# Attention on eight cores: a second buffer for the compact root, and weight and table loads issued at step 13 of a tile

## The chip, the cores and the metric

One Trainium2 chip, eight cores. Each core computes one batch element with the same program and its own inputs; no core talks to another. The time is device microseconds (us) of the slowest core. Before the change it is 2269.54 us, the median of three runs (2267.02 to 2564.17).

## What is computed

Two layers over 2048 latent tokens and 256 context tokens of width 1024. Of the reference, the part the change touches:

```python
def diff_attention(q1, q2, k1, k2, v, lam):
    s1 = jnp.einsum('bhqd,bhkd->bhqk', q1, k1, preferred_element_type=jnp.float32) * scale
    s2 = jnp.einsum('bhqd,bhkd->bhqk', q2, k2, preferred_element_type=jnp.float32) * scale
    p = jax.nn.softmax(s1, axis=-1) - lam * jax.nn.softmax(s2, axis=-1)
    return jnp.einsum('bhqk,bhkv->bhqv', p.astype(v.dtype), v)
...
for l in range(DEPTH):
    mod_lat = (jax.nn.silu(c) @ w_ada[l] + b_ada[l])[:, None, :]
    sh1, sc1, g1, sh2, sc2, g2 = jnp.split(mod_lat, 6, axis=-1)
    ...
    o = rms_norm(o_attn, subln_g) * (1.0 - lam_init)
    yf = fourier_mix(uf, w_fourier)
    yc = conformer_conv(uc, conv_w, conv_b, ln_g, ln_b, w_conv_out)
    y = jnp.concatenate([o, yf, yc], axis=-1) @ w_out
    x = x + g1 * y
```

## The kernel before

Each layer runs in stages on the five engines: the input projection, the attention, a mix stage (convolution norm and Fourier product), the output projection, and the FFN. Every engine has its own instruction list, written out in Python, and waits on semaphores. The change is in the attention stage alone.

**Tiles and steps.** A tile of the attention is 256 queries of two heads. A step (`S`) is 128 keys: PE writes the scores of a step into two PSUM banks (line 816), ACT takes their exponential into one of twelve SBUF buffers (L1298), PE multiplies with the values (L838) and adds up the rows (L871). A full tile has 18 steps. In layer 0 there are 18 tiles, of which tiles 1 and 10 have the context's queries and 2 steps only; layer 1 has 16 full tiles. `att_order` writes the order of all events once, and each engine's list is what it does in that order.

**End of a tile.** Some three steps into the next tile comes `TAKE`: DVE copies the product from PSUM (L1687) and takes the reciprocal of the sums (L1691), scaled by L1694. PE can't start the next tile's value product before that copy. The reciprocal exists in four rows only, so SP stores it to DRAM (L2045, `rcp<-arena`) and loads it again on all 128 partitions (L2049, `arena<-rcp`). Fourteen steps after TAKE, DVE scales with it (`SCALE`, L1646) and then joins and squares (`JOIN`, L1654, L1660). 24 steps after TAKE, PE adds the squares up (`NORM`, L879) and ACT takes the root in compact form, a logarithm into `lnb` (L1274) and an exponential into `rsc` (L1278). SP stores `rsc` (`ROOT`, L2029, `rs<-arena`), loads it on all partitions (`SPREAD`, L2035, `s_rall<-rs`), and DVE makes the tile's last product (`LAST`, L1670). `rsc` is one buffer, so L1278 waits until the root of the tile before has been stored.

**SP is one queue in order.** It waits at L2049 for the store of L2045 to land, at L2035 for the store of L2029, and everything behind it in its list waits with it.

**Work beside the tiles.** In steps 3 (`MOD`) and 11 (`MODT`) of most tiles PE multiplies one of the remaining pieces of the modulation (L663, L672); DVE copies and adds (L1433, L1448). Each piece has 2 MB in DRAM and 1 MB in SBUF, in two buffers that take turns; the load (`load_wa`, POOL, L1824) of piece n+2 stands in POOL's list at MODT of piece n and waits for that piece's matmuls. Behind the last piece stands `load_wout` (L1910), eight loads of one eighth of the output projection's weights. In layer 0 POOL does the convolution of the context tokens meanwhile, 62 taps at steps 1, 4, 8 and 13 of a tile (L1926, L1929); DVE does that of the latent tokens (L1559). SP loads the first of three Fourier tables (L2020, `arena<-dft`) ahead of TAKE in the middle tile of the layer.

Of the kernel before, what the change touches and what calls it, by code (L numbers as in the profile page):

```python
# [7 lines left out]
F32 = mybir.dt.float32  # L8
BF16 = mybir.dt.bfloat16
AF = mybir.ActivationFunctionType  # L10
# [4 lines left out]
KD = D // 128  # L15
# [137 lines left out]
NWA = 2  # L153
# [2 lines left out]
SQ_AT = {0: (5, 7)}  # L156
SUM_AT = 6
MODS = ((4, 16), (16, 24))
MOD_AT, MODT_AT = 3, 11
P2_AT = ((), (), (), (), (), (0, 1), (2, 3), (4, 5, 6, 7))  # L160
NWP = INW // 256

# [186 lines left out]
def build_program():  # L349
# [25 lines left out]
    def AV(off, shape, dt):  # L375
        esz = mybir.dt.size(dt)
        n = 1
        for d_ in shape:
            n *= d_
        assert off % 4 == 0 and off + n * esz <= ARENA, (off, shape)  # L380
        a = arena[:, off // 4:(off + n * esz + 3) // 4]
        if dt != F32:
            a = a.bitcast(dt)
        a = a[:, 0:n]
        if len(shape) == 2:
            a = a.rearrange("p (a b) -> p a b", b=shape[1])
        elif len(shape) == 3:
            a = a.rearrange("p (a b c) -> p a b c", b=shape[1], c=shape[2])
        return a
# [59 lines left out]
    Rall = AV(180224, (2, 512), F32)  # L449
    ofs = [AV(TA + 6144 + i * 2048, (2, 256), F32) for i in range(2)]  # L450
    sqb = [AV(TA + 10240 + i * 1024, (512,), BF16) for i in range(2)]
    lnb, rsc = AV(184320, (128,), F32), AV(184832, (128,), F32)
    ctaps = [AV(185344 + i * 1024, (NC,), F32) for i in range(2)]
    acc_first = [AV(65536 + c * 4096, (ACC1,), F32) for c in range(2)]
    acc_rest = [AV(MIX_O + 18432 + c * 9216 + 4096, (T - ACC1,), F32) for c in range(2)]
# [87 lines left out]
    n_spread = {}  # L543
# [584 lines left out]
    def _(e):  # L1128
# [39 lines left out]
        for l in range(DEPTH):  # L1168
# [99 lines left out]
            def att_root(tn):  # L1268
                n_t = n_tile(l, tn)
                u = ps[("ss", l, tn)]  # L1270
                w.wait_ge(u.filled, u.full)
                if n_t:
                    w.wait_ge(a_rs.sem, a_rs.after(n_t - 1))
                e.activation(out=lnb, in_=u.ap[:, 0:128], func=AF.Ln, scale=1.0 / 128, bias=epsT[:, 0:1]).then_inc(u.emptied, 1)  # L1274
                w.wait_ge(u.emptied, u.after)
                if n_spread[(l, tn)]:
                    w.wait_ge(st_rs.sem, st_rs.after(n_spread[(l, tn)] - 1))
                e.activation(out=rsc, in_=lnb, func=AF.Exp, scale=-0.5).then_inc(*a_rs.one())  # L1278

            def att_root_all(tn):  # L1280

# [533 lines left out]
    def _(e):  # L1815
# [18 lines left out]
        for l in range(DEPTH):  # L1834
# [68 lines left out]
            v = ps[("v", l, NT - 1, NCB - 1)]  # L1903
            w.wait_ge(v.filled, v.full)
            w.wait_ge(p_rope.sem, p_rope.after((l + 1) * NQ * 8 - 1))
            def load_wout():
                u = ps[("mod", MODS[l][1] - 1)]
                w.wait_ge(u.filled, u.full)
                for k in range(KD):
                    e.dma_start(out=w_out[:, k, :], in_=w_out_d[l, :, k * D:(k + 1) * D]).then_inc(*ld_wout.one())  # L1910

            def ctx_tap(i):
# [17 lines left out]

            for i in range(MODS[l][0], MODS[l][0] + NWA):
                load_wa(i)
            for what, arg in att_order(l):
                if what == "CTXTAP":
                    ctx_tap(arg)
                elif what == "MODT":
                    if arg + NWA < MODS[l][1]:
                        load_wa(arg + NWA)
                    elif arg == MODS[l][1] - 1:
                        load_wout()  # L1940


            items = CONV[l]
# [36 lines left out]
    def _(e):  # L1980
# [22 lines left out]
        for l in range(DEPTH):  # L2003
# [19 lines left out]
            for what, arg in att_order(l):  # L2023
                if what == "ROOT":
                    n_t, n_s = n_tile(l, arg), n_spread[(l, arg)]
                    w.wait_ge(a_rs.sem, a_rs.after(n_t))
                    if n_s >= 2:
                        w.wait_ge(ld_rs.sem, ld_rs.after(n_s - 2))
                    e.dma_start(out=rs_d[n_s % 2], in_=rsc[0:128:32, :]).then_inc(*st_rs.one())  # L2029
                elif what == "SPREAD":  # L2030
                    n_t, n_s = n_tile(l, arg), n_spread[(l, arg)]
                    w.wait_ge(st_rs.sem, st_rs.after(n_s))
                    if n_t:
                        w.wait_ge(d_att.sem, d_att.after(n_t - 1))
                    e.dma_start(out=rall[:], in_=rs_d[n_s % 2].rearrange("g q -> (g q)").partition_broadcast(128)).then_inc(*ld_rs.one())  # L2035
                if what == "TAKE" and arg == ATT_T[l] // 2:
                    u = ps[("S", l, arg - 1, len(att_tiles(l)[arg - 1][2]) - 1)]
                    w.wait_ge(u.filled, u.full)
                    load_dft(0)
                if what == "TAKE":  # L2040
                    n_t = n_tile(l, arg)
                    w.wait_ge(d_rcp.sem, d_rcp.after(n_t))
                    if n_t >= 2:
                        w.wait_ge(ld_rcp.sem, ld_rcp.after(n_t - 2))
                    e.dma_start(out=rcp_d[n_t % 2], in_=Rcs[n_t % 2][0:128:32, :]).then_inc(*st_rcp.one())  # L2045
                    w.wait_ge(st_rcp.sem, st_rcp.after(n_t))
                    if n_t:
                        w.wait_ge(d_scl.sem, d_scl.after(n_t - 1))
                    e.dma_start(out=Rall.rearrange("p a b -> p (a b)"), in_=rcp_d[n_t % 2].rearrange("g q -> (g q)").partition_broadcast(128)).then_inc(*ld_rcp.one())  # L2049
# [188 lines left out]
```

## Time and profile before

| | before |
|---|---|
| median of 3 runs | 2269.54 us |
| the profiled execution | 2267.4 us |
| its span, slowest core (core 6) | 2265.5 us |
| PE busy | 2101.7 us, 93% |
| DVE busy | 1338.2 us, 59% |
| ACT busy | 1044.2 us, 46% |
| POOL busy | 310.2 us, 14% |
| loads on the software queue | 73.93 MB, 18.3% of 16 engines' span |

The profile is of one execution, on its slowest core, in microseconds from the first instruction. A row of the order in time names start, duration, engine, line, operation and count; the brackets at its end give the idle time of the engine before it and what ended it. "SPq" and "POOLq" are issues of transfers; the start is that of the issue. Attention runs from 236 to 562 us (layer 0) and from 1371 to 1661 us (layer 1). PE and ACT are both nearly full there, DVE some 80% in layer 0.

### The profile page before, as it was taken

How to read it: one execution, taken by the hardware profiler on the slowest of the kernel's cores; microseconds unless marked ns; L12 is line 12 of the kernel's file. 1: busy time of each engine (PE TensorE's matmuls, PEld its weight loads, DVE VectorE, ACT ScalarE, POOL GpSimd, SP SyncE). 2: the span in 40 equal slices, each digit the busy share in tenths (PEclk: the TensorE clock that was granted, in tenths of full speed). 3: DMA queues.
4: the chain of work that ended last, by engine and by line, in shares of the span. 5: the costliest groups of instructions: out<-in, count | busy, mean ns of one | idle time of the engine just before them, and what ended most of it. 6: DMA issues, size and time to landing. Idle time of an engine off the chain costs nothing.

```text
span 2265.5 us, 42250 instructions; the slowest of 8 cores (2248.9 to 2265.5 us)
## 1 busy us (share of the span) xinstructions
PE 2101.7 (93%) x15202; PEld 984.3 (43%) x15202; DVE 1338.2 (59%) x1867; ACT 1044.2 (46%) x1401; POOL 310.2 (14%) x355
## 2 busy tenths in 40 slices
PE   3788889898899999999999999999999899999996
PEld 1334434344444545445544444444444344444442
DVE  2567878886464444444447768877755544434447
ACT  2444789897564111111135228999966511111124
POOL 1232434441200000000005430000010000000000
PEclk8999999999999999999999999999999999999998
DMA  9510344433352021120244003543136202202203
GB/s 181 129 38 24 57 100 100 115 78 81 144 142 56 1 57 27 31 42 1 42 131 124 1 1 74 110 89 96 44 112 170 47 10 56 56 1 43 42 1 149
DMA packets 31960, 158.72 MB, mean 70 GB/s; under 512 B 4880, under 2 KB 6800, under 8 KB 21392
## 3 DMA queue, kind: packets, MB, share of 16 engines
q0 software_dynamic: 14224, 73.93, 18.3%
q1 hardware_dynamic: 17536, 82.09, 10.9%
q8 instruction: 129, 2.11, 0.4%
q14 instruction: 71, 0.58, 0.1%
HBM read 211.90 MB, written 18.03 MB: 101 GB/s over the span
## 4 chain that ended last, share of the span: by engine, by line
PE 72%; DVE 8%; DMA 7%; issue 5%; ACT 4%; POOL 3%; DVEq 0%; SPq 0%; POOLq 0%; ACTq 0%
PE ps L1080 27%; PE ps L1100 14%; PE ps L838 10%; PE ps L816 5%; PE ps L1057 3%; PE ps L871 3%; PE ps L716 2%; DMA arena<-xT 2%; POOL arena L1882 2%; PE ps L764 2%; DMA arena<-w_in 2%; DVE arena L1538 1%; PE ps L732 1%; DVE arena L1691 1%; DMA rcp<-arena 1%
## 5 line engine op out<-in xcount | busy, mean ns | idle before, releaser
L1080 PE MATMUL ps<-arena 128*128 128x512 bf16 (+1 forms) x3168 | 659.4, 369 | 10.2 <-ACT arena L1409 10.2
L1298 ACT ACTIVATE arena<-ps 128x1024 bf16<-128x1024 f32 x580 | 550.2, 1029 | 31.7 <-PE ps L816 27.0
L1409 ACT ACTIVATE arena<-ps 128x512 f32<-128x512 f32 (+1 forms) x198 | 113.1, 573 | 771.0 <-PE ps L1080 770.8
L1080 PEld LDWEIGHTS ps<-arena 128*128 128x128 bf16 x3168 | 310.5, 98 | 350.0 <-issue 17.2
L1786 DVE TENSOR_TENSOR arena<-ps,arena 128x512 bf16<-128x512 f32 (+1 forms) x198 | 130.7, 662 | 494.2 <-PE ps L1080 473.1
L838 PE MATMUL ps<-arena 64*128 64x512 bf16 x2296 | 345.8, 384 | 17.1 <-DVE arena L1687 16.8
L1100 PE MATMUL ps<-arena 128*128 128x512 bf16 (+1 forms) x1584 | 335.2, 368 | 5.9 <-DVE arena L1804 5.9
L1559 DVE SCALAR_TENSOR_TENSOR arena<-arena,s_vT 128x496 f32<-128x496 bf16 (+2 forms) x360 | 334.8, 986 | 0.0
L1804 DVE SCALAR_TENSOR_TENSOR arena<-ps,s_modT,arena 128x512 f32<-128x512 f32 (+1 forms) x432 | 298.3, 718 | 38.3 <-PE ps L1100 13.4
L816 PE MATMUL ps<-arena 64*128 64x256 bf16 x2320 | 231.5, 274 | 23.7 <-ACT arena L1298 15.9
L1100 PEld LDWEIGHTS ps<-arena 128*128 128x128 bf16 x1584 | 154.2, 98 | 178.1 <-issue 13.3
L816 PEld LDWEIGHTS ps<-arena 64*128 64x128 bf16 x2320 | 101.9, 95 | 192.7 <-issue 140.5
L1133 ACT ACTIVATE arena<-ps 128x512 bf16<-128x512 f32 (+2 forms) x137 | 75.2, 577 | 145.2 <-PE ps L716 90.1
L838 PEld LDWEIGHTS ps<-arena 64*128 64x128 bf16 x2296 | 90.2, 94 | 105.1 <-issue 83.1
L716 PE MATMUL ps<-arena 128*128 128x512 bf16 (+1 forms) x608 | 132.7, 367 | 0.0
L1974 POOL DMA_DIRECT2D arena<-w_ffn x12 | 6.6, 547 | 909.5 <-PE ps L1100 680.6
L1057 PE MATMUL ps<-arena 128*128 128x512 bf16 (+1 forms) x576 | 119.1, 367 | 0.5 <-DVE arena L1433 0.2
L1882 POOL TENSOR_TENSOR arena<-arena 128x512 bf16<-128x512 f32 x64 | 92.8, 1453 | 171.0 <-DVE arena L1538 171.0
L1584 DVE TENSOR_TENSOR arena<-ps,s_ropec 128x512 f32<-128x512 f32 x64 | 44.3, 692 | 88.4 <-POOL arena L1882 76.9
L871 PE MATMUL ps<-arena,s_cmat 128*32 128x256 bf16 x2320 | 94.3, 278 | 0.7 <-DVE arena L1691 0.6
L1474 DVE SCALAR_TENSOR_TENSOR arena<-arena,s_gm 128x512 f32<-128x512 f32 (+1 forms) x112 | 80.1, 752 | 20.8 <-ACT arena L1147 9.9
L716 PEld LDWEIGHTS ps<-arena 128*128 128x128 bf16 x608 | 59.8, 99 | 63.5 <-issue 4.0
(129 smaller groups left out, 1683.4 us busy)
## 6 DMA issues: line engine op xcount, KB each, us to landing
arena<-w_ada POOLq DMA_DIRECT2D x24, 1024.0 KB, 9.7
arena<-w_ffn POOLq DMA_DIRECT2D x24, 1024.0 KB, 16.0
arena<-rcp SPq DMA_DIRECT2D x34, 512.0 KB, 3.9
arena<-xT SPq DMA_DIRECT2D x7, 2048.0 KB, 16.5
arena<-w_in POOLq DMA_DIRECT2D x18, 512.0 KB, 14.2
arena<-w_ffn POOLq DMA_DIRECT2D x12, 768.0 KB, 10.2
arena<-dft SPq DMA_DIRECT2D x6, 1453.5 KB, 10.0
xs<-arena SPq DMA_DIRECT2D x4, 2048.0 KB, 7.5
```

Source lines behind the costliest of these rows:

```text
L716: ins = e.matmul(u.ap[:, 0:W], lhsT=w_inp[ch // 2][:, k, ch % 2 * 128:(ch % 2 + 1) * 128], rhs=hT[:, k, 0:W], start=(k == 0), stop=(k == K ...
L816: ins = e.matmul(sb[:, odd, m * 256:(m + 1) * 256], lhsT=QK[r, qk_place(4 + 2 * m + p), kb * 128:(kb + 1) * 128], rhs=QK[r, qk_place(2 * m ...
L838: ins = e.matmul(ob[:, bank, :], lhsT=V[r, kb, 2 * p + bank, 0:128], rhs=E[r, bank, :], start=(ki == 0 and not second), stop=(ki == len(kb ...
L871: ins = e.matmul(u.ap[32 * g:32 * g + 32, 0:256], lhsT=ones_bf[:, 0:32], rhs=E[:, g // 2, (g % 2) * 256:(g % 2) * 256 + 256], start=(ki == ...
L1057: ins = e.matmul(u.ap[:, 0:W], lhsT=w_out[:, k, m * 128:(m + 1) * 128], rhs=mixT[:, k, t0:t0 + W], start=(k == 0), stop=(k == KD - 1))
L1080: ins = e.matmul(u.ap[:, 0:W], lhsT=wb[:, k, jj * 128:(jj + 1) * 128], rhs=h2T[:, k, t0:t0 + W], start=(k == 0), stop=(k == KD - 1))
L1100: ins = e.matmul(u.ap[:, 0:W], lhsT=w2b[:, jj, m * 128:(m + 1) * 128], rhs=ab[:, jj, 0:W], start=(jj == 0), stop=(jj == gn - 1))
L1298: e.activation(out=Ebufs[n_s % NE], in_=ps.pair(u.bank), func=AF.Exp, scale=0.125).then_inc(u.emptied, 1)
L1559: e.scalar_tensor_tensor(out=acc, in0=z, scalar=wt, in1=acc, op0=ALU.mult, op1=ALU.add).then_inc(*d_tap.one())
L1786: e.tensor_tensor(out=ab[:, jj, 0:W], in0=g.ap[:, 0:W], in1=sgs[n_up(l, gi, i, jj) % 2][:, 0:W], op=ALU.mult).then_inc(g.emptied, 1)
L1804: e.scalar_tensor_tensor(out=XR[ti][:, m, :], in0=u.ap[:, 0:W], scalar=modT[:, l, 40 + m, col:col + 1], in1=XR[ti][:, m, :], op0=ALU.mult, ...
L1882: e.tensor_tensor(out=QK[:, qk_place(ch), t0:t0 + W], in0=t1b[l][ch % 2][:, 0:W], in1=t2b[l][ch % 2][:, 0:W], op=ALU.add).then_inc(*p_rope ...
```

## The change

Three edits.

1. `lnb` and `rsc` become two buffers `rsc[0]` and `rsc[1]` in the same bytes. The logarithm is written into one of them and the exponential is taken in place. ACT waits ahead of the logarithm for the store of the root two tiles back, where it waited ahead of the exponential for that of one tile back.
2. POOL keeps a list of due loads. MODT appends one (behind the last piece it appends two, halves of the output projection's weights, four transfers each); at step 13 (`LOAD_AT`) of a tile POOL waits for the scores of that step and issues the first of the list.
3. SP issues the first Fourier table at step 13 of the same middle tile, where it stood ahead of the next TAKE and waited for a score of a tile earlier.

```diff
-MOD_AT, MODT_AT = 3, 11
+MOD_AT, MODT_AT, LOAD_AT = 3, 11, 13
...
-    lnb, rsc = AV(184320, (128,), F32), AV(184832, (128,), F32)
+    rsc = [AV(184320, (128,), F32), AV(184832, (128,), F32)]
...
-                e.activation(out=lnb, in_=u.ap[:, 0:128], func=AF.Ln, scale=1.0 / 128, bias=epsT[:, 0:1]).then_inc(u.emptied, 1)
+                n_s = n_spread[(l, tn)]
+                if n_s >= 2:
+                    w.wait_ge(st_rs.sem, st_rs.after(n_s - 2))
+                e.activation(out=rsc[n_s % 2], in_=u.ap[:, 0:128], func=AF.Ln, scale=1.0 / 128, bias=epsT[:, 0:1]).then_inc(u.emptied, 1)
                 w.wait_ge(u.emptied, u.after)
-                if n_spread[(l, tn)]:
-                    w.wait_ge(st_rs.sem, st_rs.after(n_spread[(l, tn)] - 1))
-                e.activation(out=rsc, in_=lnb, func=AF.Exp, scale=-0.5).then_inc(*a_rs.one())
+                e.activation(out=rsc[n_s % 2], in_=rsc[n_s % 2], func=AF.Exp, scale=-0.5).then_inc(*a_rs.one())
...
-            def load_wout():
+            def load_wout(ks):
                 u = ps[("mod", MODS[l][1] - 1)]
                 w.wait_ge(u.filled, u.full)
-                for k in range(KD):
+                for k in ks:
...
+            loads = []
             for what, arg in att_order(l):
                 if what == "CTXTAP":
                     ctx_tap(arg)
                 elif what == "MODT":
                     if arg + NWA < MODS[l][1]:
-                        load_wa(arg + NWA)
+                        loads.append(arg + NWA)
                     elif arg == MODS[l][1] - 1:
-                        load_wout()
+                        loads.extend([range(0, 4), range(4, KD)])
+                elif what == "S" and arg[1] == LOAD_AT and loads:
+                    u = ps[("S", l, arg[0], arg[1])]
+                    w.wait_ge(u.filled, u.full)
+                    it = loads.pop(0)
...
-                    e.dma_start(out=rs_d[n_s % 2], in_=rsc[0:128:32, :]).then_inc(*st_rs.one())
+                    e.dma_start(out=rs_d[n_s % 2], in_=rsc[n_s % 2][0:128:32, :]).then_inc(*st_rs.one())
...
-                if what == "TAKE" and arg == ATT_T[l] // 2:
-                    u = ps[("S", l, arg - 1, len(att_tiles(l)[arg - 1][2]) - 1)]
+                if what == "S" and arg[0:2] == (ATT_T[l] // 2, LOAD_AT):
+                    u = ps[("S", l, arg[0], arg[1])]
                     w.wait_ge(u.filled, u.full)
                     load_dft(0)
```

ACT's list at tile 3 of layer 0, where the roots of tiles 0 and 1 stand three exponentials apart (L1298 is the exponential of a step, L1274 and L1278 the root; `st_rs` counts stored roots). Before:

```order
L1274 ACTIVATE arena<-ps,s_epsT 128x128 [waits bank7_filled]
L1278 ACTIVATE arena<-arena 128x128 [waits bank7_emptied]
L1298 ACTIVATE arena<-ps 128x1024 [waits bank0_filled,t_sum]
L1298 ACTIVATE arena<-ps 128x1024 [waits bank2_filled]
L1298 ACTIVATE arena<-ps 128x1024 [waits bank0_filled]
L1274 ACTIVATE arena<-ps,s_epsT 128x128 [waits bank7_filled,a_rs]
L1278 ACTIVATE arena<-arena 128x128 [waits bank7_emptied,st_rs]
L1298 ACTIVATE arena<-ps 128x1024 [waits bank2_filled]
```

And now:

```order
L1277 ACTIVATE arena<-ps,s_epsT 128x128 [waits bank7_filled]
L1279 ACTIVATE arena<-arena 128x128 [waits bank7_emptied]
L1299 ACTIVATE arena<-ps 128x1024 [waits bank0_filled,t_sum]
L1299 ACTIVATE arena<-ps 128x1024 [waits bank2_filled]
L1299 ACTIVATE arena<-ps 128x1024 [waits bank0_filled]
L1277 ACTIVATE arena<-ps,s_epsT 128x128 [waits bank7_filled,a_rs]
L1279 ACTIVATE arena<-arena 128x128 [waits bank7_emptied]
L1299 ACTIVATE arena<-ps 128x1024 [waits bank2_filled]
```

No instruction moves on ACT; the wait for the stored root is gone from the second pair.

POOL's list at the end of layer 0's attention (L1926 and L1929 are one context tap, `bank7_filled` is the last modulation piece's matmul, `bank2_filled` the scores of a step). Before:

```order
L1929 TENSOR_TENSOR arena<-arena 128x256 [waits p_prod]
L1910 DMA arena<-w_out 128x1024 [waits bank7_filled]
L1910 DMA arena<-w_out 128x1024 x7
L1926 TENSOR_SCALAR arena<-arena,s_vT 128x256 [waits p_tap]
L1929 TENSOR_TENSOR arena<-arena 128x256 [waits p_prod]
L1953 TENSOR_TENSOR arena<-arena 128x512 [waits t_sum,bank5_emptied]
```

And now:

```order
L1930 TENSOR_TENSOR arena<-arena 128x256 [waits p_prod]
L1911 DMA arena<-w_out 128x1024 [waits bank2_filled,bank7_filled]
L1911 DMA arena<-w_out 128x1024 x3
L1927 TENSOR_SCALAR arena<-arena,s_vT 128x256 [waits p_tap]
L1930 TENSOR_TENSOR arena<-arena 128x256 [waits p_prod]
L1911 DMA arena<-w_out 128x1024 [waits bank2_filled]
L1911 DMA arena<-w_out 128x1024 x3
L1964 TENSOR_TENSOR arena<-arena 128x512 [waits t_sum,bank5_emptied]
```

The eight transfers stand in two halves now, each behind a step's scores, with one tap between them. The modulation loads keep their places among the taps and get the same second wait. SP's rows stand in the same order as before; only the score that the Fourier table waits for is another.

## Rows read from the trace of the kernel before

**Rows 1.** The page's first line: span, cores.
```profile
span 2265.5 us, 42250 instructions; the slowest of 8 cores (2248.9 to 2265.5 us)
```
**Rows 2.** Waits from 236 to 566 us: waiter, waited for, us, times, longest.
```profile
DVE arena L1687 <- PE ps L838: 14.5, 10, 3.3
PE ps L816 <- ACT arena L1298: 13.0, 6, 6.2
PE ps L838 <- DVE arena L1687: 12.1, 7, 4.2
DVE arena L1646 <- DMA arena<-rcp: 11.1, 6, 4.8
ACT arena L1278 <- DMA rs<-arena: 9.4, 2, 6.0
```
**Rows 3.** DVE in order of time: the copies that open TAKE.
```profile
281.43 1.22 DVE L1687 COPY arena<-ps 128x1024 f32<-128x1024 f32 x1
308.36 1.22 DVE L1687 COPY arena<-ps 128x1024 f32<-128x1024 f32 x1 [2.37 <-PE ps L838]
326.38 1.22 DVE L1687 COPY arena<-ps 128x1024 f32<-128x1024 f32 x1 [0.36 <-PE ps L838]
344.59 1.23 DVE L1687 COPY arena<-ps 128x1024 f32<-128x1024 f32 x1 [0.56 <-PE ps L838]
441.97 1.21 DVE L1687 COPY arena<-ps 128x1024 f32<-128x1024 f32 x1
467.78 1.22 DVE L1687 COPY arena<-ps 128x1024 f32<-128x1024 f32 x1 [3.28 <-PE ps L838]
521.95 1.23 DVE L1687 COPY arena<-ps 128x1024 f32<-128x1024 f32 x1 [2.43 <-PE ps L838]
543.62 1.22 DVE L1687 COPY arena<-ps 128x1024 f32<-128x1024 f32 x1
1518.10 1.23 DVE L1687 COPY arena<-ps 128x1024 f32<-128x1024 f32 x1 [2.25 <-PE ps L838]
1537.41 1.22 DVE L1687 COPY arena<-ps 128x1024 f32<-128x1024 f32 x1
```
**Rows 4.** SP's issues in order of time.
```profile
284.98 0.50 SPq L2045 DMA_DIRECT2D rcp<-arena  x1
291.00 0.31 SPq L2049 DMA_DIRECT2D arena<-rcp  x1
291.41 0.50 SPq L2029 DMA_DIRECT2D rs<-arena  x1
...
507.41 0.50 SPq L2045 DMA_DIRECT2D rcp<-arena  x1
509.15 0.32 SPq L2049 DMA_DIRECT2D arena<-rcp  x1
...
525.57 0.51 SPq L2045 DMA_DIRECT2D rcp<-arena  x1
532.27 0.32 SPq L2049 DMA_DIRECT2D arena<-rcp  x1
```
**Rows 5.** POOL in order of time, the two kinds of load.
```profile
281.35 0.60 POOL L1824 DMA_DIRECT2D arena<-w_ada  x1 [23.29 <-PE ps L663]
523.62 0.60 POOL L1910 DMA_DIRECT2D arena<-w_out  x1 [17.79 <-PE ps L663]
```
**Rows 6.** Windows: PE, PEld, DVE, ACT, POOL busy, then PE's granted clock.
```profile
297.00:301.00 4.00, 4.00 (x34) 1.96 (x34) 2.86 (x6) 2.85 (x4) 0.00 (x0) 0.50 0.21 71
545.00:549.00 4.00, 4.00 (x24) 1.80 (x26) 3.89 (x5) 1.29 (x2) 0.00 (x0) 0.50 0.02 5
```
**Rows 7.** The page's transfers: count, KB each, us to landing.
```profile
arena<-w_ada POOLq DMA_DIRECT2D x24, 1024.0 KB, 9.7
arena<-rcp SPq DMA_DIRECT2D x34, 512.0 KB, 3.9
```
**Rows 8.** DVE in order of time: two operations beside POOL's and alone.
```profile
347.59 0.83 DVE L1694 TENSOR_SCALAR arena<-arena,s_lamcol 128x256 f32<-128x256 f32 x1
506.92 0.35 DVE L1694 TENSOR_SCALAR arena<-arena,s_lamcol 128x256 f32<-128x256 f32 x1
516.64 1.22 DVE L1646 TENSOR_TENSOR arena<-arena 128x1024 f32<-128x1024 f32 x1
580.20 2.06 DVE L1646 TENSOR_TENSOR arena<-arena 128x1024 f32<-128x1024 f32 x1
```

More of the change, by code:

```diff
@@ L1937, in _ @@
                     if arg + NWA < MODS[l][1]:
-                        load_wa(arg + NWA)
+                        loads.append(arg + NWA)
                     elif arg == MODS[l][1] - 1:
-                        load_wout()
+                        loads.extend([range(0, 4), range(4, KD)])
[3 more added lines that the diff above has]
+                    it = loads.pop(0)
+                    if it in range(MODS[l][1]):
+                        load_wa(it)
+                    else:
+                        load_wout(it)
+            assert not loads
             items = CONV[l]
```

## The prediction, made before the changed kernel was run

> **What bounds the kernel now.** I read the page first, then the waits of the two attention stretches, then DVE, SP, POOL and ACT there in order of time. The page says that the slowest core spans 2265.5 us and the fastest 2248.9 [rows 1]. The change touches attention alone, 326 us of layer 0 and 290 us of layer 1. There PE and ACT feed each other step by step, and a tile takes as long as both let it: 18.2 us from TAKE to TAKE in layer 0 (326.38 to 344.59, [rows 3]). Whatever stretches such an interval goes into the span whole, since all later stages come behind the attention on the same engines.
>
> The waits name two stretchers in layer 0 [rows 2]. ACT stood 9.4 us, in two waits of which the longer is 6.0, at the exponential of the compact root until a root was stored; PE stood 13.0 us for ACT's exponentials, the longest wait 6.2. And PE stood 12.1 us for DVE's copy at TAKE, the longest 4.2; DVE came late to that copy partly because it had stood 11.1 us for the reciprocals to come back. Usually DVE is early there: it waited for PE ten times, 14.5 us in all.
>
> Four intervals show what it costs. From 281.43 to 308.36 is 26.9 us, from 441.97 to 467.78 is 25.8, from 521.95 to 543.62 is 21.7, and in layer 1 from 1518.10 to 1537.41 is 19.3 [rows 3]. The first two hold the two ACT waits. The last two hold the load of the output projection's weights.
>
> The cause in both kinds is one store. With nothing else moving, SP issues the reciprocals' store and 1.7 us later their load (507.41, 509.15). With the modulation's load issued 3.6 us ahead (281.35, [rows 5]), it takes 6.0 us (284.98, 291.00), and the root's store stands behind it until 291.41. With the weights' load issued at 523.62, it takes 6.7 us (525.57, 532.27) [rows 4].
>
> The Trainium skill (DMA: Bandwidth & Descriptors, section on queues, rings and completion order) says that a DMA engine takes turns between the queues that have work, one packet at a time. By that rule a small store would wait for about a packet, hiding the collision, and only the second buffer and part of the load's delay would be left to win, about 7 us, so 2262 us. The trace disagrees for the store, 6.0 and 6.7 against 1.7 us; it decides.
>
> **What the change does, part by part.**
>
> *Second buffer.* No instruction is added. The second root's exponential no longer waits for the first root's store. The new wait, on the store two roots back, is over long before in a normal tile (a tile is 18 us). With the loads moved, the store would be free sooner too, so either edit alone removes most of this stall, and together they count once.
>
> *Modulation loads.* Where do they go? TAKE comes about three steps into a tile, a step is about 1 us, so step 13 is 10 to 11 us after TAKE. A load takes 9.7 us to land [rows 7], so it ends 20 to 21 us after TAKE, which is 2 to 3 us after the next TAKE; the next reciprocal's store is issued 3.6 us after it (281.43 to 284.98 is 3.55). The load is out of the way by about 1 us. The reciprocals' own trip, store 1.7 and load 3.9, is over by 9 us after TAKE, before step 13. The root's trip is over by about 12 us after TAKE, while the load issued at 10 to 11 still prepares. The next use of a modulation buffer is in the tile after the next, so PE doesn't wait for it.
>
> *Term A, the interval 281.43 to 308.36.* Without the stall it should be a normal tile, 18.2 us, plus the second root's two short activations and the wait for its sum, 1.3 us as an estimate: 19.5. Gain 26.9 - 19.5 = 7.4 us. It is more than the 6.2 of the wait since after the wait PE's clock was granted at half, 1.2 instead of 2.4 GHz, for the 4 us from 297 [rows 6], and a half-speed PE does 2 us of work less. Bounds 6.2 and 8.7 (26.9 - 18.2).
>
> *Term B, 441.97 to 467.78.* The same, 25.8 - 19.5 = 6.3 us at most. But TAKE at 441.97 was late already: no bracket stands at it, so DVE came last. Its cause, the chain of three transfers of the two-step tile behind one another on SP, stays. And POOL's nine or ten taps that ran ahead of it from the modulation load of tile 9 now start ten microseconds later and lie beside DVE's busiest 10 us. Beside POOL a DVE operation takes 0.83 instead of 0.35 us, another 2.06 instead of 1.22 [rows 8]. I take 2.5 us back: gain 3.8. Bounds 1.5 and 6.3.
>
> *Term C, 521.95 to 543.62.* A tile without such a load is 18.0 to 18.2: gain 3.6. Behind it the clock was at half from 545 to 549 [rows 6], with PE busy throughout: another 2 us. Gain 5.6. Now half the load is issued 10 to 11 us after TAKE, in two tiles. Eight transfers made two of SP's transfers late, until about 17 us after their issue; half of them should be done in 9 to 10 us, as one modulation load is, so they end ahead of the next store. Bounds 3.6 and 6.
>
> *Term D, layer 1.* A normal tile there is 17.8 us; 1537.41 - 1518.10 = 19.3 leaves 1.5. Smaller lateness in earlier tiles of that layer may add 0.7, an estimate from the size of the others' remainder. Gain 2.2. In this tile the Fourier table and half the weights now start together at step 13, 1.45 MB and 1 MB in SBUF; DVE is 3 us early at the TAKE that follows it (2.25 at 1518.10), so up to 2 us of delay is covered. Bounds 0.5 and 2.2.
>
> *Fourier table in layer 0.* SP issued it behind the SPREAD of the tile, at about step 14 already, so its place hardly moves; but a modulation load now starts beside it. What covers it is DVE's work ahead of SCALE, some 8 us after the reciprocal's store. Cost zero if the two are over in 14 us, up to 3 us if not; that is inside B's lower bound.
>
> *POOL's taps in the other tiles.* They move from the stretch behind TAKE to the one ahead of the next TAKE. They slow about as much DVE work there as they free here. DVE's slack at TAKE is 0.36 to 2.4 us [rows 3], and the wait for the reciprocals goes. I take zero; bounds a gain of 3 us and a loss of 4 over some ten tiles.
>
> The Trainium skill (SBUF — State Buffer, section on who interferes with whom) says that a DVE operation with two SBUF inputs and a GpSimd operation that reads SBUF exclude each other, and the second one stands until the first is done. The rows agree in kind: 2.06 against 1.22 us. That gives the slower rival below its mechanism.
>
> **The sum.** 7.4 + 3.8 + 5.6 + 2.2 = 19.0 us. The profiled execution took 2267.4 us for a span of 2265.5, so it would take 2248.4. The median before is 2269.54, 2.1 above the profiled one, so the forecast is 2250.5 us. All cores run the same program and the slowest is only 1% above the fastest, so I give every core about the same gain; if the second slowest gained less, that costs a microsecond or two.
>
> **The rivals.**
>
> *Half the gain* (chance 0.22): the loads still reach into the next store. The margin of 1 us is thin, and a load that lands after 12 us instead of 9.7 makes the store late by 2 in every tile. Then DVE waits as it did, C and D halve (3.9 instead of 7.8), and B is lost to the taps and the Fourier table (1.5). 7.4 + 1.5 + 3.9 - 3 = 9.8, so 2260 us.
>
> *More* (0.14): the taps leave the stretch behind TAKE, where PE waits for DVE's small operations, each of some ten tiles gives 0.3 us (3 us), and B comes in full (6.3) together with half of what made TAKE at 441.97 late (2): 7.4 + 8.3 + 5.6 + 2.2 + 3 = 26.5, so 2243 us.
>
> *Slower* (0.04): POOL's taps block DVE's scaling and joining, three operations just ahead of TAKE. If each stands 0.84 us, as 2.06 less 1.22 [rows 8], and three taps' worth of DVE work as much again, DVE comes 4 us later in ten tiles of layer 0; less 1 us of slack that is 3 us per tile and 30 in all, against the 19 gained: 2280 us. It decides from 1.9 us per tile on. Against it: the taps were beside DVE's work before too, and the slack absorbed it. By the skill's rule of exclusion the stand could be as long as a whole POOL operation.
>
> *The change does nothing* (0.05): the collision is not with the software queue but with something that moves along, and the root's exponential finds another wait, as for its sum. 2267 to 2270 us. Against it speak the free store of 1.7 us in a tile without a load.
>
> **How the numbers follow.** The forecast has 0.55: 2250.5, its own range 2246 to 2255. The range of 2240 to 2261 adds most of "half" and of "more" and leaves out about 0.15. Faster or slower is said from 2% on, 45 us, about what a measurement of this kernel can tell from no change. All four stalls together are less than that, and the slower rival too unless its price per tile doubles. So within 2% has 0.97, faster 0.02, slower 0.01.
>
> **What would show it.** In the changed trace the wait of ACT's root for `rs<-arena` should be gone. The reciprocals' load should be issued 1.7 to 2.2 us behind their store in nearly every tile. The four intervals should be 19.5, 22, 18.1 and 17.9 us, and the windows at half clock behind the first and third should be gone, with the second shorter. PE's wait for DVE's copy should fall from 12.1 to some 5 us in layer 0. POOL's taps should start 10 us after TAKE, and DVE's scaling beside them may read 1.7 to 2 us. The prediction is wrong if stores stay at 6 us, if TAKE has no bracket in the normal tiles of layer 0, or if the interval behind the second two-step tile grows.

## The result, and the profile after

The ratio of the changed kernel's time to that of before is 0.9958, 95% interval 0.9942 to 0.9974: about 2259.4 us for 2268.96 (median of 6), a gain of 9.5 us where 19.0 were forecast. It is inside the range given (2240 to 2261) and outside the likeliest case's own (2246 to 2255); it is the range's upper part, there for the rival of half the gain, that holds it. It is no difference of 2%.

The time is that of the slowest of eight cores. To see small effects I also use the mean span of cores: in some executions one die (four cores) or both show a lower granted clock and run longer, so the mean takes only dies on which each core's mean granted clock is above 0.974. It has a standard error of 0.4 to 0.5 us for before and of 0.4 to 1.3 us for a variant, so a gain is known to 0.6 to 1.4 us. By this mean the changed kernel, measured a second time beside before, is at 2249.5 us and before at 2262.4, a gain of 12.9. In that group the slowest core's time, the median of two executions, is 2259.3 against 2270.5, a gain of 11. The cores of one kernel now lie further apart: the standard deviation of these spans is 4.4 us for before and 6.3 for the change. The first line of the page, for [rows 1] of before, 2248.9 to 2265.5:

```profile
span 2256.7 us, 42269 instructions; the slowest of 8 cores (2238.2 to 2256.7 us)
```

So the slowest core keeps somewhat less than the mean wins. In the profiled execution the interval A, as will be seen, is longest in the three slowest cores and in core 6.

The waits of layer 0's attention from 236 to 566 us on core 5, the slowest of this execution (before's was core 6); the columns are those of [rows 2]:

```profile
PE ps L838 <- DVE arena L1688: 16.9, 9, 4.5
DVE arena L1688 <- PE ps L838: 13.2, 9, 2.4
...
DVE arena L1671 <- DMA s_rall<-rs: 8.4, 4, 3.3
...
DVE arena L1647 <- DMA arena<-rcp: 4.6, 3, 2.1
PE ps L816 <- ACT arena L1299: 3.6, 6, 2.3
```

ACT's wait for the root's store is gone, DVE's for the reciprocals is 4.6 where core 6 of before had 11.1, and PE's for ACT 3.6 where it had 13.0. But PE's wait for DVE's copy at TAKE is 16.9 us on this core, where 12.1 was read before and some 5 forecast. Over the eight cores it is 13.2 in the mean (10.8 to 16.9) against 12.7 before: it did not fall. DVE now waits for the root's values on all partitions (L1671), 8.4 us.

The TAKEs that answer to [rows 3], DVE in order of time, same core:

```profile
284.00 1.22 DVE L1688 COPY arena<-ps 128x1024 f32<-128x1024 f32 x1
307.52 1.22 DVE L1688 COPY arena<-ps 128x1024 f32<-128x1024 f32 x1
327.20 1.22 DVE L1688 COPY arena<-ps 128x1024 f32<-128x1024 f32 x1 [0.78 <-PE ps L838]
344.99 1.22 DVE L1688 COPY arena<-ps 128x1024 f32<-128x1024 f32 x1 [0.38 <-PE ps L838]
...
441.80 1.22 DVE L1688 COPY arena<-ps 128x1024 f32<-128x1024 f32 x1
465.51 1.21 DVE L1688 COPY arena<-ps 128x1024 f32<-128x1024 f32 x1
...
521.92 1.22 DVE L1688 COPY arena<-ps 128x1024 f32<-128x1024 f32 x1 [2.41 <-PE ps L838]
539.71 1.23 DVE L1688 COPY arena<-ps 128x1024 f32<-128x1024 f32 x1 [0.66 <-PE ps L838]
...
1510.43 1.23 DVE L1688 COPY arena<-ps 128x1024 f32<-128x1024 f32 x1 [2.25 <-PE ps L838]
1528.38 1.22 DVE L1688 COPY arena<-ps 128x1024 f32<-128x1024 f32 x1 [2.41 <-PE ps L838]
```

A to D are the intervals of the prediction's terms. Here A is 23.5 us, and the tile behind it 19.7; B is 23.7; C is 17.8; D 17.9 (1528.38 ends it). No bracket stands at 307.52: DVE was the late one, as at 465.51. Means over the eight cores of the two profiled executions, in us:

| interval | before | after | gain | forecast |
|---|---|---|---|---|
| A | 25.5 | 22.7 | 2.8 | 7.4 |
| the tile behind A | 18.0 | 19.4 | -1.4 | 0 |
| B | 24.1 | 21.6 | 2.5 | 3.8 |
| around B: the two-step tile and one full tile ahead, one behind | 41.4 | 42.7 | -1.3 | 0 |
| C and the last tile | 40.6 | 34.2 | 6.4 | 5.6 |
| layer 0, first to last TAKE | 299.5 | 289.7 | 9.8 | 16.8 |
| layer 1, first to last TAKE | 269.9 | 267.6 | 2.3 | 2.2 |

What happens in A on core 5. PE in order of time, the matmul that waits for TAKE:

```profile
308.89 1.47 PE L838 MATMUL ps<-arena 64*128 64x512 bf16 x6 [4.51 <-DVE arena L1688]
```

DVE in order of time, from its wait up to the TAKE at 307.52:

```profile
297.60 1.06 DVE L1671 SCALAR_TENSOR_TENSOR arena<-arena,s_gcol,s_rall 128x512 bf16<-128x512 f32 x1 [3.29 <-DMA s_rall<-rs]
298.58 6.23 DVE L1560 SCALAR_TENSOR_TENSOR arena<-arena,s_vT 128x528 f32<-128x528 bf16 x6
304.74 1.21 DVE L1647 TENSOR_TENSOR arena<-arena 128x1024 f32<-128x1024 f32 x1
306.12 0.69 DVE L1655 TENSOR_TENSOR arena<-arena 128x512 f32<-128x512 f32 x1 [0.17 <-DVE arena L1647]
306.92 0.69 DVE L1661 TENSOR_TENSOR arena<-arena 128x512 bf16<-128x512 f32 x1
```

SP's issues ahead of that, the reciprocals' and the root's trip:

```profile
287.48 0.50 SPq L2056 DMA_DIRECT2D rcp<-arena  x1
289.17 0.31 SPq L2060 DMA_DIRECT2D arena<-rcp  x1
289.58 0.50 SPq L2040 DMA_DIRECT2D rs<-arena  x1
292.43 0.32 SPq L2046 DMA_DIRECT2D s_rall<-rs  x1
```

POOL's load of the tile, in order of time:

```profile
296.11 0.61 POOL L1825 DMA_DIRECT2D arena<-w_ada  x1 [35.43 <-PE ps L816]
```

The window behind the TAKE: its length, busy PE, PEld, DVE, ACT, POOL, the granted clock, the transfers' share, GB/s:

```profile
308.00:312.00 4.00, 3.11 (x18) 1.47 (x20) 3.89 (x6) 1.02 (x1) 0.00 (x0) 0.50 0.00 0
```

The reciprocals' store takes 1.7 us again (287.48 to 289.17; [rows 4] had 6.0), so that collision is gone. Over all tiles and cores its median is 1.7 us where before had 5.3. But the root's spread, issued at 292.43, lets DVE go only at 297.60. It is not this core's own load that holds it. The transfers from 292 to 297 us, by queue, count, MB and share of 16 engines:

```profile
q1 hardware_dynamic: 147, 0.27, 36.3%
q8 instruction: 1, 0.02, 1.1%
```

The load goes by the software queue, q0, and its first packet moves at 297.4, when the spread's have ended.

Then six taps of the convolution take 6.23 us, with POOL's context taps beside them (they start behind the load, at 296.75); alone six take 4.16. SCALE, JOIN and TAKE come behind them in DVE's order. PE stands 4.51 us, and its clock is granted at half behind that, 1.2 GHz, as in [rows 6].

### The profile page after: what moved, and what is told of

It is laid out like the page before. It is cut to its first block, busy times and chain, and to the rows that moved or that the text cites. A ratio compares the mean times of both kernels' runs of the same rounds, so it can differ in the third digit from the quotient of the medians.

```text
span 2256.7 us, 42269 instructions; the slowest of 8 cores (2238.2 to 2256.7 us)
## 1 busy us (share of the span) xinstructions
PE 2099.1 (93%) x15202; PEld 984.8 (44%) x15202; DVE 1328.4 (59%) x1867; ACT 1041.6 (46%) x1401; POOL 311.8 (14%) x355
## 3 DMA queue, kind: packets, MB, share of 16 engines
q0 software_dynamic: 14224, 73.93, 17.9%
## 4 chain that ended last, share of the span: by engine, by line
PE 76%; DVE 7%; issue 5%; ACT 4%; DMA 4%; POOL 3%; DVEq 0%; POOLq 0%; ACTq 0%; SPq 0%
PE ps L1080 27%; PE ps L1100 14%; PE ps L838 11%; PE ps L816 6%; PE ps L1057 5%; PE ps L871 3%; PE ps L716 2%; PE ps L764 2%; POOL arena L1883 2%; DMA arena<-w_in 2%; ACT arena L1299 1%; DVE arena L1539 1%; DMA arena<-xT 1%; PE ps L732 1%; DVE arena L1688 1%
## 5 line engine op out<-in xcount | busy, mean ns | idle before, releaser
L1080 PE MATMUL ps<-arena 128*128 128x512 bf16 (+1 forms) x3168 | 658.2, 368 | 10.4 <-ACT arena L1410 10.4
L838 PE MATMUL ps<-arena 64*128 64x512 bf16 x2296 | 345.2, 383 | 19.4 <-DVE arena L1688 19.3
L1560 DVE SCALAR_TENSOR_TENSOR arena<-arena,s_vT 128x496 f32<-128x496 bf16 (+2 forms) x360 | 327.0, 966 | 0.3 <-issue 0.3
L1805 DVE SCALAR_TENSOR_TENSOR arena<-ps,s_modT,arena 128x512 f32<-128x512 f32 (+1 forms) x432 | 298.3, 718 | 38.3 <-PE ps L1100 13.4
L1100 PEld LDWEIGHTS ps<-arena 128*128 128x128 bf16 x1584 | 154.2, 98 | 177.9 <-issue 13.2
L1475 DVE SCALAR_TENSOR_TENSOR arena<-arena,s_gm 128x512 f32<-128x512 f32 (+1 forms) x112 | 80.1, 752 | 20.2 <-ACT arena L1147 9.2
```

The source lines that it names most:

```text
L838: ins = e.matmul(ob[:, bank, :], lhsT=V[r, kb, 2 * p + bank, 0:128], rhs=E[r, bank, :], start=(ki == 0 and not second), stop=(ki == len(kb ...
L1080: ins = e.matmul(u.ap[:, 0:W], lhsT=wb[:, k, jj * 128:(jj + 1) * 128], rhs=h2T[:, k, t0:t0 + W], start=(k == 0), stop=(k == KD - 1))
L1100: ins = e.matmul(u.ap[:, 0:W], lhsT=w2b[:, jj, m * 128:(m + 1) * 128], rhs=ab[:, jj, 0:W], start=(jj == 0), stop=(jj == gn - 1))
L1560: e.scalar_tensor_tensor(out=acc, in0=z, scalar=wt, in1=acc, op0=ALU.mult, op1=ALU.add).then_inc(*d_tap.one())
L1805: e.scalar_tensor_tensor(out=XR[ti][:, m, :], in0=u.ap[:, 0:W], scalar=modT[:, l, 40 + m, col:col + 1], in1=XR[ti][:, m, :], op0=ALU.mult, ...
```

## The experiments

Each gives the mean span of the cores and, in brackets, that of before in the same group of runs, then the ratio of the slowest cores' times with its interval.

**1. The buffer alone, the loads alone.** Before with only the second buffer, and the change with the single buffer put back:

```diff
-lnb, rsc = AV(184320, (128,), F32), AV(184832, (128,), F32)
+rsc = [AV(184320, (128,), F32), AV(184832, (128,), F32)]
```

> Before, with the second buffer for the root alone; all loads stay where they were. My theory (the gain comes from the loads, and the buffer only takes away a 9.4 us sum of ScalarE waits that follows from late loads): 2263 to 2268 us, at most 5 us below before; the first interval between joins of layer 0 that holds a modulation load (25.5 us in the mean of the cores before, 22.7 after the change) stays above 24. Rival (the buffer carries the gain): 2259 to 2261 us and the interval at 22.7. Either way ScalarE waits for the root's store 0 us instead of 9.4, and no gap of TensorE's instruction issue behind the modulation's matmuls.

> After, with the single buffer for the root put back; the loads stay at step 13 and the Fourier table too. My theory (loads carry the gain): 2259 to 2263 us; ScalarE's wait for the root's store is back, but each under 2 us. Rival (the buffer carries it): 2266 to 2269. The gaps in TensorE's issue of 0.6 to 1.5 us behind the modulation's matmuls should be there as in the changed kernel, since they would come from the load's place.

The buffer alone: 2260.9 us (2260.8), ratio 0.9997, 0.9944 to 1.005. A falls from 25.5 to 23.7, a little below the 24 expected, and the tile behind it rises from 18.0 to 19.4; ACT no longer stands, and PE stands 20.5 us for all of its waits on DVE's copy in the mean instead of 13.6. The stall only changed its name. The loads alone: 2247.8 (2260.8), ratio 0.9917, 0.9885 to 0.995. That is a gain of 13.0, against 12.9 for both, known to 0.8 and 1.4 us, so the buffer adds nothing that these runs can tell. ACT's waits for the root's store are back, up to 3.0 us in a core. Whether the buffer costs something beside the moved loads stays open: without it A and the tile behind it are 21.3 and 18.2 us, less than the change's 22.7 and 19.4. POOL's load, with the taps behind it, leaves 12.5 to 12.9 us behind TAKE there in every core and DVE's six taps take 5.54 us in seven; with both edits it leaves at 12.1 in six of eight.

**2. The output projection's load alone** at step 13, in halves; the rest is before:

```diff
-                        load_wout()
+                        loads.extend([range(0, 4), range(4, KD)])
```

> Before, with only the output projection's load in two halves at step 13; modulation loads, the table and the single buffer as before. My theory: the third interval of layer 0 and its last tile give 6.3 us and layer 1's 2.2 us as in the changed kernel, so 2259 to 2262 us, all of the change's net gain, since the modulation loads' gain of 5.4 us in two intervals is taken back by 1 to 2 us in each tile around them. Rival (modulation loads carry half of the net gain): 2264 to 2266.

2250.4 (2260.8), ratio 0.9926, 0.9892 to 0.996. C reads 17.8 and the last tile 16.4 as in the changed kernel; A and B stay at 26.2 and 24.2. Layer 1 takes 266.7 us, less than the changed kernel's 267.6. So this piece carries 10.4 of the 12.9 us, and ten moved modulation loads in layer 0 and six in layer 1 together 2.5, give or take 1.5. By the slowest core's time even that isn't seen: the medians, taken as above, are 2257.4 us here, 2255.3 with all loads moved and the single buffer, and 2259.6 and 2259.3 for the change's two measurements.

**3. The loads at steps 11, 9 and 15**, and the changed kernel once more beside them. For 11 and 9 the loads are also queued earlier, at MOD instead of MODT; the Fourier table stays at 13:

```diff
-MOD_AT, MODT_AT, LOAD_AT = 3, 11, 13
+MOD_AT, MODT_AT, LOAD_AT = 3, 11, 9
```

> After, with the modulation and output-projection loads issued at step 11 of the same tile (queued when the product has read its buffer), two steps earlier; the table stays at 13. If the tail of the load at the next tile's step 3 is what makes TensorE's issue gap behind the modulation's matmuls (0.6 to 1.5 us each, 1 to 5 us in layer 0 by core), these gaps fall to nearly 0, and the time to 2254 to 2257 us, if the compact reciprocal's round trip is still clear of the load. Rival (the gaps have another cause): they stay and the time is 2258 to 2261; if a load at step 11 meets the root's round trip instead, the wait for its spread grows and the time is 2262 or more.

> The changed kernel once more, beside the others of this group. If the second buffer costs something when the loads are at step 13, as the single-buffer run suggests (spans of undisturbed cores 2247.8 us in the mean there), the cores' mean is 2249 to 2251 us here; if that was chance, 2247 to 2248.

> After, with the modulation and output-projection loads at step 9 instead of 13, so some 4.5 us earlier. The gaps in TensorE's issue began 8.0 to 9.6 us after the load's issue in the changed kernel and 9.9 to 11.2 us after it with the load at 11, at the same instructions. If they come from a load that is still moving there, they are gone with the load at 9 (it is over by then), which gives 2 us in each layer; layer 1 goes from 267.6 to 266 us between its first and last join. Rival (the place in the program makes them, whatever the load does): they stay at 0.4 to 1.5 us each. The time is 2254 to 2262: the load now meets the root's and reciprocal's trips of its own tile, which may cost what the gaps give.

> After, with the loads at step 15, some 2.2 us later. If a load still moving makes TensorE's issue gaps, they grow to 2 to 3.5 us each and come at each modulation tile, and begin 6 to 8 us after the load's issue; the time is 2264 to 2275. Rival (place alone): gaps of the same size and a time of 2257 to 2262.

| loads at step | mean span (before) | ratio | A | gaps in layer 0, layer 1 |
|---|---|---|---|---|
| before's place | 2262.4 | 1 | 25.5 | 0.1, 0.3 |
| 9 | 2258.1 (2262.4) | 1.0002 (0.998 to 1.0024) | 25.6 | 1.5, 0.2 |
| 11 | 2251.5 (2260.8) | too few executions | 22.1 | 1.1, 1.1 |
| 13, the change, measured again | 2249.5 (2262.4) | 0.9958 (the first measurement's) | 22.3 | 2.4, 1.4 |
| 15 | 2250.3 (2262.4) | 0.9947 (0.9931 to 0.9964) | 21.5 | 3.8, 1.9 |

The gaps are idle times of PE of 0.3 us and more for which the profile shows no releaser ("issue"), in us per core. Before has next to none. Here is one of the changed kernel, first PE in order of time, core 5:

```profile
505.12 0.39 PE L816 MATMUL ps<-arena 64*128 64x256 bf16 x4 [1.41 <-issue]
```

And the windows up to it, columns as in the window above:

```profile
500.00:502.00 2.00, 2.00 (x34) 1.07 (x28) 0.87 (x2) 2.00 (x4) 1.85 (x3) 1.00 1.02 213
502.00:504.00 2.00, 1.71 (x50) 0.69 (x44) 1.40 (x2) 1.82 (x3) 1.70 (x4) 1.00 0.73 152
504.00:505.00 1.00, 0.00 (x0) 0.00 (x0) 1.00 (x1) 0.27 (x1) 0.85 (x3) 1.00 0.04 8
```

PE runs dry at 503.71, right behind the modulation's 32 matmuls, with the modulation load issued at 495.76 still moving (it fills the transfers until about 503.9, and its last packet ends at 505.05). What else moved from 502.6 to 503.2 us, in the columns of the transfers above:

```profile
q0 software_dynamic: 15, 0.12, 97.7%
q8 instruction: 1, 0.02, 9.7%
```

The packet of the instruction queue has 16 KB and runs from 502.70 to 503.64; PE goes on 1.48 us behind its end. That is so at each gap: in all 36 of the changed kernel PE goes on 1.3 to 1.6 us after such a packet ended (1.2 to 1.6 in those of all the runs), while the load's last packet ends anywhere from 1.5 us before PE goes on to 1.2 after. So it is this packet that PE waits for. The gaps stand at few places of the program, most of them around the modulation's matmuls in the tiles that start with TAKE 6, 14, 21 and 22, counted from 0 over both layers.

What the load does is to make the packet late. Behind TAKE 21, in layer 1, the packet starts 3.0 to 3.6 us ahead of the modulation's matmuls with the load cut to an eighth (below), and there is no gap; with the whole load at step 13 it starts 0 to 1.2 us ahead, and each of the eight cores has one. With the load later the gaps grow, with it at 9 layer 1 has almost none, though layer 0 keeps 1.5 us. The expected size at 15 (2 to 3.5 us each) was too large, they were 0.4 to 2.6. What in the load delays the packet is not shown: the packet itself takes 0.9 to 1.2 us either way.

Step 11 was no help: the gaps are halved, not gone as expected, and the tile behind A takes 20.1 us instead of 19.2. The changed kernel's second measurement, a gain of 12.9 beside the single buffer's 13.0, gives no sign that the buffer costs anything in the mean, within the 1.5 us that the two are known to.

Step 9 lost 8 us, all in A, B and the tiles behind. Core 3 there says why, SP's issue of the spread:

```profile
290.20 0.32 SPq L2046 DMA_DIRECT2D s_rall<-rs  x1
```

And DVE's use of it:

```profile
300.77 0.75 DVE L1671 SCALAR_TENSOR_TENSOR arena<-arena,s_gcol,s_rall 128x512 bf16<-128x512 f32 x1 [8.84 <-DMA s_rall<-rs]
```

The spread took over 10 us beside a load issued 0.8 us ahead of it, at 289.40; clear of one it takes 3.2. The packet turns of the Trainium skill (DMA: Bandwidth & Descriptors, section on queues, rings and completion order) would let it pass in little more than that, as I read the rule; by this row it doesn't.

**4. What makes DVE late in A and B: POOL's taps or the load.** The taps held for their own step; the taps cut to 8 columns; the loads cut to an eighth. The last edit reaches all six moved modulation loads of layer 1 and the first six of layer 0, A's among them. The other four of layer 0 (pieces 12 to 15, which the formula takes for layer 1's) stay whole, B's among them:

```diff
+                    u = ps[("S", l, step[0], step[1])]
+                    w.wait_ge(u.filled, u.full)
                     ctx_tap(arg)
```
```diff
-                acc = acc_at(c, N, NC)
+                acc = acc_at(c, N, NC)[:, 0:8]
```
```diff
+            ks = slice(0, KD if i < MODS0 or i - MODS[l][0] < NWA else 1)
```

> After, with POOL's context taps held until the scores of their own step (1, 4, 8, 13) are there, instead of starting as soon as POOL is free. If POOL's four taps beside VectorE's own six taps (6.23 us for six against 4.16 alone) are what makes VectorE late in the two clusters with a context tile, the tile after the first cluster falls from 19.4 to 18 us and the first interval by 1 us: 2 to 3 us in all, the cores' mean 2245 to 2248. Rival (the root's spread is late, not the taps): no change, 2249 to 2251, or up to 3 us more where the held taps meet the next scaling and joining.

> After, with POOL's context taps cut to 8 of their 256 columns; the context convolution is left out for the other columns, so this prices POOL's work beside VectorE and is no candidate. If that work is what makes VectorE late in the clusters (its six taps took 6.23 us beside POOL and 4.16 alone), then more than the held taps give: the first interval 22.5 to 20 to 21, the tile after it 19.3 to 18, the mean of the cores 2243 to 2246 against 2249.5 of the changed kernel. Rival (the root's spread is late through the modulation load that it shares the transfers with): under 1 us, 2248.5 to 2250.

> After, with each later modulation load cut to an eighth (128 KB instead of 1 MB); the later pieces of the modulation are then computed from stale weights for the rest, so this prices the loads and is no candidate. If the load beside the root's trip is what leaves the first interval at 22.5 us and the eighth at 21.4 instead of 19.5 and 22 minus the rest, they fall to 20 to 21, the issue gaps vanish, and the mean of the cores is 2242 to 2246 (layer 0 from 289 to 283 us between its first and last join). If POOL's taps and VectorE's own work make the rest, the intervals stay within 0.5 us of the changed kernel's and only the gaps' 2 us per layer go: 2246 to 2248.

Taps held: 2247.1 (2262.4), ratio 0.9932, 0.9916 to 0.9948; A is 21.1 and the tile behind it 18.5. Small taps: 2241.3 (2260.2), ratio 0.9892, 0.9843 to 0.994. Small loads: 2244.9 (2260.2), ratio 0.9906, 0.9868 to 0.9945. A's parts over the eight cores (us behind its first TAKE; six taps' duration):

| | spread's values used at | second six taps | A |
|---|---|---|---|
| the change | 11.6 to 14.1 | 5.54 to 6.31 | 22.7 |
| small loads | 11.6 to 12.1 | 5.54 to 6.48 | 21.9 |
| small taps | 11.6 to 12.0 | 4.16 to 4.21 | 19.4 |

DVE of core 5 with small taps, behind its first TAKE of A at 277.6:

```profile
289.20 0.75 DVE L1671 SCALAR_TENSOR_TENSOR arena<-arena,s_gcol,s_rall 128x512 bf16<-128x512 f32 x1 [1.30 <-DMA s_rall<-rs]
289.87 4.21 DVE L1560 SCALAR_TENSOR_TENSOR arena<-arena,s_vT 128x528 f32<-128x528 bf16 x6
294.00 1.22 DVE L1647 TENSOR_TENSOR arena<-arena 128x1024 f32<-128x1024 f32 x1
296.80 1.22 DVE L1688 COPY arena<-ps 128x1024 f32<-128x1024 f32 x1
```

POOL's taps beside DVE's cost most, 6.1 us of the mean span (a gain of 19.0 against 12.9, known to 1.6). Without them all eight cores have A at 19.1 to 19.6, though PE's gaps there are larger, 4.2 us in layer 0 and 2.0 in layer 1. That the 19.0 equals the forecast is no proof of it: before paid for the taps as well (its first six of DVE's took 5.3 us beside them in A), and no run takes them out of before. The exclusion that the Trainium skill states (SBUF — State Buffer, section on who interferes with whom) agrees: 6.23 against 4.16 us for DVE's six.

The loads cost less: 2.4 us (15.3 against 12.9), which is not clear of its noise of 1.6. Most of that are the gaps. They are gone in layer 1 (0.05 us) and behind the loads that were cut in layer 0, while behind those left whole they stand as before, so layer 0 has 1.8 us of them. A fell only to 21.9 instead of the 20 to 21 expected: the sum came as expected, not its parts.

What makes the spread late in A stays open. In the changed kernel's profiled execution its values were used at 13.6 to 14.1 us behind TAKE in cores 1, 2 and 5, the slowest three, at 12.9 in core 6, and at 11.6 to 12.1 in the other four. The core's own load is not the cause, as its first packet moves 13.4 us behind TAKE or later, in each core after the last of the spread's. With small loads no core has it, but with small taps and whole loads none has either. Transfers of the other cores at the same time are a rival that no run here tests.

**5. A better version.** Two tries, both with the taps held. Each modulation load in two halves, queued at the product and issued at steps 7 and 13; and whole loads at 13 with the taps at the start of the tile, where before had them:

```diff
-MOD_AT, MODT_AT, LOAD_AT = 3, 11, 13
+MOD_AT, MODT_AT, LOAD_AT, HALF_AT = 3, 11, 13, 7
```
```diff
-CTX_TAPS_AT = (1, 4, 8, 13)
+CTX_TAPS_AT = (1, 2, 3, 4)
```

> The version that the runs so far point to: taps held as in the held-taps run, and each modulation load in two halves of 512 KB, the first at step 7 (behind the root's and reciprocal's trips), the second at step 13 (over before the next modulation matmuls). If a load still moving makes the issue gaps, none is left over 0.3 us; if the load at step 9 lost 8 us because 1 MB at once lay beside the root's trip in the first clusters, a half at step 7 costs at most half of that there. Expected: mean of the cores 2243 to 2247, time 2249 to 2254. Rival (any load in the first cluster's tile beside the root's trip costs its whole length): 2256 to 2262.

> After, with POOL's context taps placed at steps 1, 2, 3 and 4 of each tile and held until the scores of their step are there, so they run right behind the join, where before's did (between 281.99 and 288.4 us at the first context cluster of core 6), clear of VectorE's second six taps, its scaling and its joining. If their place is what the run with small taps priced (it was 8 us under the changed kernel in the mean of the cores, 2241.3 against 2249.5), this one keeps all of the computation and gets most of that: first interval 19.5 to 20.5, tile after it near 18.2, mean of the cores 2242 to 2245, time 2247 to 2251. Rival (POOL's work costs wherever it stands, through VectorE's first taps and reciprocal): 2246 to 2249 in the mean, no better than the taps held at their old steps (2247.1). Gaps in TensorE's issue stay as they are.

Halves: 2251.2 (2260.2), ratio 0.9936, 0.9898 to 0.9973. The mean is above the 2243 to 2247 expected. Layer 1 takes 266.2 us, the least of the complete kernels, but the first half meets the root's trip in A (DVE waited 5.2 us for the spread in core 1, 6.0 in core 5), and A is 23.6. Early taps: 2248.4 (2263.6), ratio 0.994, 0.9926 to 0.9953, which is the rival's range and what the held taps gave. Here DVE's second six taps are back at 4.16 us in six cores, but the spread's values come at 12.1 to 15.7 us, in core 4:

```profile
299.69 0.75 DVE L1671 SCALAR_TENSOR_TENSOR arena<-arena,s_gcol,s_rall 128x512 bf16<-128x512 f32 x1 [5.18 <-DMA s_rall<-rs]
```

The root's two trips are longer in this run: the second store is issued 9.2 to 11.6 us behind TAKE, with small taps 8.8 to 9.0. Why is open; no run tells POOL's share from that of the other cores' transfers. The best complete kernels by the mean are those with the taps held or at the start: their gains in the mean, 15.3 and 15.2 us, are 2.4 and 2.3 above the change's, known to 1.7, so neither is surely better than it.

## Why the forecast was right in kind and wrong in size

- *One store behind a load makes both kinds of stall*: right. The store is back at 1.7 us in the median and within 2.2 in 229 of 272, eight cores with 34 tiles each (the two-step tiles have 7.1 to 7.9, as in before), ACT's wait for the root is gone.
- *Either edit alone removes most of it, and they count once*: wrong for the buffer. Alone it brought nothing, since DVE and not ACT comes last once ACT is let go; the loads alone brought everything that both bring.
- *Term A, "a normal tile plus 1.3", 7.4 us*: got 2.8, and 1.4 back in the next tile. Of the 4.6 missing, 1.4 are the base: it was read on the slowest core, 26.9, where the mean has 25.5. The rest is the end, 22.7 for 19.5; the 19.5 was right as a floor, with small taps A is 19.4. The failed step is that the taps' move was priced in B only, and taken as zero elsewhere, since they would slow as much work as they free. By durations that nearly holds: DVE's first six taps fell from 5.3 to 4.16 us and its second six rose from 4.16 to 5.5 to 6.3. But the second six stand right ahead of SCALE and TAKE, and what they lose PE waits for.
- *"The root's trip is over by about 12 us, while the load still prepares"*: true for the load, whose first packet moves 13.4 us behind TAKE, but the trip took until 12.9 to 14.1 us in four of eight cores, for a reason that stays open. The window at half clock therefore stays behind A on core 5.
- *Term B, 3.8*: got 2.5, with 1.3 lost around it. The interval itself came out as forecast, 21.6 for 22.0; it was 24.1 in the mean before, not 25.8. B did not grow; the interval ahead of it, from the two-step tile's TAKE, did, from 19.5 to 20.2.
- *Terms C and D, 5.6 and 2.2*: right. 6.4 with the last tile, 2.3 for the layer. The run with this load alone gained 10.4 us of the 12.9: 6.1 in layer 0, 3.2 in layer 1. On core 5 the clock is at 1.00 from 541 to 549.
- *"PE doesn't wait for it"*: true of the data, wrong of PE. The load is still moving at the next modulation's matmuls, some 8 us after its issue, a packet of the instruction queue comes late beside it, and PE runs dry: 2.2 us in layer 0, 1.6 in layer 1. No term had it.
- *Fourier table at zero*: no sign against it; not tried by itself.
- *Every core gains the same*: not quite; the slowest gained 9.5 and, by two executions, 11, the mean 12.9, and the cores lie further apart than before.
- The rival "half the gain" gave 2260 and the kernel is there, but not by its way: it wanted the stores late and C and D halved. Its number was luck, and so is it that the range, widened for it, holds the result. "Slower" had the right mechanism, POOL's taps against DVE, at a fifth of its price (6.1 us for 30), and mostly around A and B instead of in ten tiles.

## What to carry over

A load moved off one small transfer lies somewhere else: list every small round trip, and every burst of short instructions, in the 10 us behind its new place. Work that waits in order behind the load on its issuing engine moves as well, and is priced where it lands. A stall named on one engine may be covered by a second one just behind it; take the first away alone on the trace, and look who is late next, before counting it.

## What the runs showed that was not expected

TensorE has idle times without a releaser, 0.3 to 3.2 us each, and each ends 1.2 to 1.6 us after a 16 KB packet of the instruction queue has ended. A 1 MB load that moves at the time makes that packet late: in layer 1 such times add up to 0.05 us per core with the load cut to an eighth, 1.4 to 1.6 with it whole at step 13, 1.9 at step 15. And a 256 KB spread takes 3.2 us alone and over 10 when a 1 MB load was issued 0.8 us ahead of it.
